# The values' product with the backward direction's weights moves from VectorE to GpSimd

**Profile.** How to read it: one execution, slowest core, us unless ns; L and a number is a source line. 1 busy time by engine, 2 the same in 40 slices (tenths; PEclk the granted TensorE clock), 3 DMA queues, 4 the chain that set the end, 5 groups by cost and what they waited for, 6 DMA issues and landing times.

```text
span 3029.5 us, 39264 instructions; the slowest of 8 cores (3023.8 to 3029.5 us)
## 1 busy us (share of the span) xinstructions
PE 2556.1 (84%) x13512; PEld 1232.2 (41%) x13512; DVE 1291.4 (43%) x2888; ACT 770.0 (25%) x1563; POOL 206.0 (7%) x244
## 2 busy tenths in 40 slices
PE   3985859999996768999998584999999768599998
PEld 3443424444443433444445242444444433244444
DVE  2338734421226854432132883452122487444212
ACT  2401232431320132242041113234123012324311
POOL 1010000001001000000000100000100100000000
PEclk9985579999996558999998656999999755799999
DMA  8647615557347733645644761464545571145551
GB/s 144 95 126 131 104 24 71 84 84 98 46 70 165 128 60 46 85 74 79 88 62 73 172 112 35 63 90 70 77 67 84 138 120 43 28 71 76 84 84 56
DMA packets 221993, 258.05 MB, mean 85 GB/s; under 512 B 12904, under 2 KB 202344, under 8 KB 221800
## 3 DMA queue, kind: packets, MB, share of 16 engines
q0 software_dynamic: 207104, 227.69, 48.2%
q1 hardware_dynamic: 14696, 27.85, 2.9%
HBM read 436.99 MB, written 12.65 MB: 148 GB/s over the span
## 4 chain that ended last, share of the span: by engine, by line
PE 69%; DVE 17%; issue 9%; ACT 3%; DMA 1%; DVEq 1%; SPq 0%; ACTq 0%
PE psum L439 69%; DVE s_arena L910 2%; DVE s_Cst L907 2%; DVE s_ftile L907 2%; DVE s_Cd L907 1%; DVE s_p0t L907 1%; DVE s_ftile L910 1%; DVEq L51 1%; ACT s_u_fm L709 1%; ACT s_ftile L709 1%; DVE s_tmpb L907 1%; DVE s_rd L1155 1%; DVE s_vw_ext L907 1%; DVE s_dn L910 1%; DVE s_arena L907 1%
## 5 line engine op out<-in xcount | busy, mean ns | idle before, releaser
L439 PE MATMUL psum<-s_u_fm,s_wslot 128*128 128x512 bf16 x4352 | 986.3, 382 | 18.7 <-ACT s_u_fm L709 14.9
L439 PEld LDWEIGHTS psum<-s_u_fm,s_wslot 128*128 128x128 bf16 x4352 | 428.2, 99 | 542.2 <-issue 37.4
L439 PE MATMUL psum<-s_arena,s_wslot 128*128 128x512 bf16 x1792 | 413.6, 379 | 0.0
L439 PE MATMUL psum<-s_wslot,s_u_fm 128*128 128x512 bf16 x1280 | 292.0, 390 | 26.0 <-ACT s_u_fm L709 19.5
L910 DVE SCALAR_TENSOR_TENSOR s_x_fm<-psum,s_modfm,s_x_fm 128x512 f32<-128x512 f32 x128 | 96.1, 750 | 417.0 <-PE psum L439 416.8
L439 PEld LDWEIGHTS psum<-s_arena,s_wslot 128*128 128x128 bf16 x1792 | 175.3, 98 | 211.4
L439 PE MATMUL psum<-s_vw_ext,s_p0t 64*64 64x129 bf16 (+1 forms) x768 | 219.7, 334 | 32.0 <-ACT s_Cd_bf L709 32.0
L709 ACT ACTIVATE s_ftile<-psum 128x512 f32<-128x512 f32 x224 | 133.7, 597 | 387.5 <-PE psum L439 385.7
L709 ACT ACTIVATE s_tmpb<-psum 128x512 bf16<-128x512 f32 x256 | 152.0, 595 | 264.3 <-PE psum L439 263.7
L439 PEld LDWEIGHTS psum<-s_wslot,s_u_fm 128*128 128x128 bf16 x1280 | 127.3, 100 | 187.2 <-issue 45.3
L907 DVE TENSOR_TENSOR s_arena<-s_tmpb 128x512 bf16<-128x512 bf16 x192 | 81.6, 425 | 237.1 <-ACT s_tmpb L709 236.9
(11 more groups left out here) (127 smaller groups left out, 2225.2 us busy)
## 6 DMA issues: line engine op xcount, KB each, us to landing
s_wslot<-w_ff POOLq DMA_DIRECT2D x56, 1024.0 KB, 9.3
s_wslot<-w_in POOLq DMA_DIRECT2D x52, 1024.0 KB, 11.3
s_wslot<-w_ada POOLq DMA_DIRECT2D x48, 1024.0 KB, 11.1
s_wslot<-poolm POOLq DMA_DIRECT2D x32, 1024.0 KB, 8.6
s_wslot<-w_branch POOLq DMA_DIRECT2D x24, 512.0 KB, 12.1
s_cin<-cinit SPq DMA_DIRECT2D x32, 258.0 KB, 8.4
c_out<-s_Cfin SPq DMA_DIRECT2D x32, 258.0 KB, 8.2
s_wslot<-w_out POOLq DMA_DIRECT2D x8, 1024.0 KB, 13.6
```

The source lines that it names most:

```text
L439: return t_.matmul(out, lhsT=lhsT, rhs=rhs, start=start, stop=stop)
```

**Timings so far.**

- time, median of 3: 3111.67 us (3035.63 to 3271.51)
- profiled execution: 3031.01 us
- span of its slowest core, all cores: 3029.5 us, 3023.8 to 3029.5 us
- busy share PE / DVE / ACT / POOL: 84% / 43% / 25% / 7%
- chain that ended last: PE / DVE / issue / ACT: 69% / 17% / 9% / 3%
- weight loads (`w_ff`, `w_in`, `w_ada`, `poolm`) from issue to landing, median: 9.3, 11.3, 11.1, 8.6 us
- mean granted TensorE clock of that core: 0.857

**Task.**

```python
w_state = jnp.exp(bL[:, None, :] - b + ic - m_new[:, None, :])
decay = jnp.exp(bL + m - m_new)
C_new = decay[..., None, None] * C + jnp.einsum('bsh,bshd,bshe->bhde', w_state, kc, vc)
...
h_f, Cf, nf, mf = mlstm_scan(qh, kh, vh, i_f, logf_f, C0[:, 0], n0[:, 0], m0[:, 0])
...
h_b, Cb, nb, mb = mlstm_scan(flip(qh), flip(kh), flip(vh), flip(i_b), flip(logf_b), C0[:, 1], n0[:, 1], m0[:, 1])
```

**Change tried.** GpSimd does the product for the backward direction (heads 4 to 7 of `vw_ext`), and VectorE keeps the forward one and the column of weights. GpSimd's product stands in its queue behind the load of the fourth pooling block and ahead of all further loads of the layer. The readers of `vw_ext`, and the writers of `y_a` over `v_tm`, wait for both engines.

```diff
--- before.py
+++ after.py
@@ -253,7 +253,7 @@
         d_m = sig("d_m", per=72)
         d_ms = sig("d_ms", per=8)
         d_dec, d_wst = sig("d_dec", per=2), sig("d_wst", per=8)
-        d_vw = sig("d_vw", per=3)
+        d_vw, g_vw = sig("d_vw", per=2), sig("g_vw", per=1)
         d_p0 = sig("d_p0", per=32)
         d_cs = sig("d_cs", per=6)
         d_cd, d_cu = sig("d_cd", per=32), sig("d_cu", per=32)
@@ -563,7 +563,8 @@
                         m = mm(ps[:, hd * 128:(hd + 1) * 128], kf_fm[:, hd, tok(t)], q_fm[:, hd, tok(t)])
                     m.then_inc(p_s.sem, 1)
 
-                q.wait_ge(d_vw.at(l, 2))
+                q.wait_ge(d_vw.at(l, 1))
+                q.wait_ge(g_vw.at(l))
                 q.wait_ge(ev(l, "kt", 6))
                 q.wait_ge(ev(l, "kt", 7))
                 q.wait_ge(d_p0.at(l, 31))
@@ -1080,15 +1083,15 @@
                 q.wait_ge(a_wst.at(l, 0))
                 q.wait_ge(ev(l, "v", 6))
                 q.wait_ge(ev(l, "v", 7))
-                for dr in range(2):
-                    tt(vw_ext[:, :, dr * 4:dr * 4 + 4, 0:128], v_tm[:].rearrange("p t (h e) -> p t h e", h=4),
-                       wst[:, :, dr * 4:dr * 4 + 4].unsqueeze(3).to_broadcast([128, NT, 4, 128]), ALU.mult).then_inc(d_vw.sem, 1)
+                tt(vw_ext[:, :, 0:4, 0:128], v_tm[:].rearrange("p t (h e) -> p t h e", h=4),
+                   wst[:, :, 0:4].unsqueeze(3).to_broadcast([128, NT, 4, 128]), ALU.mult).then_inc(d_vw.sem, 1)
                 copy(vw_ext[:, :, :, 128], wst[:]).then_inc(d_vw.sem, 1)
                 for k, (al, ng) in enumerate(units[:4]):
                     q.wait_ge(p_ada.at(l, k))
                     ada_evac(al, ng, bank("adag", l)[:, 4 * k:4 * k + 4])
                 copies(l, "d", p_d, gh(d_fm))
                 q.wait_ge(d_vw.at(l, 1))
+                q.wait_ge(g_vw.at(l))
                 copies(l, "ya", p_ya, gh(y_a), lambda i: pscale[:, l, i // 2:i // 2 + 1])
                 q.wait_ge(p_ya.at(l, 7))
                 for t in range(NT):
@@ -1296,6 +1299,14 @@
                 if l:
                     q.wait_ge(p_sgu.at(l - 1, 7))
                 g_.dma_start(out=wsgu[:].rearrange("p g q -> p (g q)"), in_=w_sguT[l]).then_inc(wsgu_ld.sem, 16)
+                load_to(("pool", l, 1, 1))
+                q.wait_ge(a_wst.at(l, 0))
+                q.wait_ge(ev(l, "v", 6))
+                q.wait_ge(ev(l, "v", 7))
+                if l == 0:
+                    q.wait_ge(d_init.pre(0))
+                g_.tensor_tensor(out=vw_ext[:, :, 4:8, 0:128], in0=v_tm[:].rearrange("p t (h e) -> p t h e", h=4),
+                                 in1=wst[:, :, 4:8].unsqueeze(3).to_broadcast([128, NT, 4, 128]), op=ALU.mult).then_inc(g_vw.sem, 1)
                 load_to(("ff2", l, 3, 1))
```

**After the run.** Run time went up by 2.0%.

With the product on GpSimd the kernel took 3092.92 us, median of 4 executions (3091.18 to 3348.7). The ratio to the kernel before is 1.0196, 95% interval [1.0182, 1.0211]: slower by 1.96%, and since the interval takes in 2%, whether it is slower by more than that stays open. Some executions of either kernel were lengthened on one die or both by a lower TensorE clock, whatever the kernel (before: 3031.61 to 3271.51 us); the ratio leaves them out, and about 3032 us is the undisturbed time of before, not the median of 3111.67.

What follows compares the result with a forecast made beforehand. VectorE was taken to set the pace where the change acts, with TensorE then waiting for held pooling loads: about 14 us a layer, 56 us over four, on 3035.6 us, with a tail upward; predicted 3100 us, range 3065 to 3165.

Steps and rivals of the forecast that it cites:

- the size of GpSimd's product: Product of the values moved to GpSimd: put at 8.8 us, twice VectorE's 4.42 us, bounds 4.42 to 13.3 us.
- the base from which the forecast was reckoned: Time of the kernel before: 3035.6 us, its lowest measured time, supported by the profiled 3031.0 us.
- That TensorE would wait for late pooling loads: Before the last pooling tiles: four loads queued behind GpSimd's product go out together near 974.2; last tile ends near 993, against 980.7.
- the 4.4 us taken off VectorE: One product of 4.42 us leaves VectorE; alone that would give about 4.4 us in each of four layers, 18 us in all.
- a few us if both engines slow each other: While VectorE and GpSimd both compute: a few us more per layer, on top of 12 us, giving about 14 us.
- 19 us (974.2 to 993): Second layer: four loads, 4 MB, need 13 us beyond a start of some 3 us; last lands near 990, tile ends near 993.
- A layer was put at 14 us later: Each layer: 12 us later, 8 to 17 us within the bounds, plus a few us; about 14 us, 56 us over four layers.
- a tail: Whole kernel: an upward tail on the 56 us over four layers, its size not stated in the prediction.
- The strongest way to the other side: GpSimd as fast as VectorE, loads land in 9 us each; a layer loses 5 us, time near 3055 us; within 2% had 0.37.
- The chance of 0.60 for slower by over 2%: Whole kernel: slower by over 2% 0.60, within 2% 0.37, faster by over 2% 0.03.

Runs made afterwards that it cites:

- the run in which GpSimd began 0.08 us ahead of VectorE: The changed kernel with all pooling loads ahead of GpSimd's product, and VectorE's copy of the weights' column moved ahead of its own product; ratio 1.0012, median 3040.16 us.
- the four kernels that had both: The change (1.0196); it with all pooling loads first (1.0033); that with the column copied first (1.0012); the change with half of GpSimd's product back on VectorE (1.0169).

**Why the prediction was right in its mechanism and wrong in its figures.**

The main cause of the slowdown is the place of the product in GpSimd's queue, not the product. Four pooling loads of 1 MB each had gone out while VectorE was still at its chain of small gate operations. Now they stood behind GpSimd's wait for that chain and behind its product, and went out 11.3 us after the products began. From their issue to the masks of the scores it takes about 23 us, where the kernel before needed 18 to 19 us from the products on. With the product left on GpSimd and these loads put ahead of it the kernel took 1.0033 times the time of before; with no arithmetic on GpSimd and only its queue held until VectorE had done both products it took 1.019 times, against 1.0196 for the change. With that hold ended already where the products begin it took 3051.6 us against 3032.2 us: 17 of the 64 us that the four layers lost between products and masks come from loads that are held until then, and the rest from the 11.3 us after that. Two steps of the prediction failed: the size of GpSimd's product, which was taken to run beside VectorE's, and the base from which the forecast was reckoned.

- That TensorE would wait for late pooling loads, and that this outweighs the 4.4 us taken off VectorE: right. TensorE's idle time put down to these loads went from 10.0 us to 142.8 us.
- The GpSimd product, put at 8.8 us (4.4 to 13.3): it measured 11.28 us. This is the term of the sum that was mis-sized. It was taken for a slower engine at work beside VectorE. In the run in which GpSimd began 0.08 us ahead of VectorE its product took 7.07 us and VectorE's 11.28 instead of 4.42; in the change it is the same 7 us of work behind 4.4 us in which it stood for VectorE's product. The pair takes 11.3 us in either order. The prediction had "a few us if both engines slow each other", which was the right place and a vague price. The Trainium skill, "SBUF — State Buffer", "Who interferes with whom", says that a VectorE instruction with two SBUF inputs and a GpSimd instruction that reads SBUF exclude each other for the whole instruction, and that the order of issue decides who waits. The traces agree in both orders (4.42 and 11.28, 7.07 and 11.28), and by that rule no overlap should have been counted at all.
- The 4.4 us taken off VectorE in each layer: they were not there to be had. With all pooling loads ahead of the product VectorE came to its next work 11.3 us after the products began, against 8.8 us before, since its copy of the column of weights, right behind its own product, took 7.13 us instead of 0.30. The four layers lost 7.9 us between product and masks where the prediction, without the hold, had put a gain of 18 us.
- From the issue of the loads to the end of the last pooling tile the prediction had 19 us (974.2 to 993); it measured 20.2 us (992.39 to 1012.62).
- A layer was put at 14 us later, 56 us in all; it was 15.3 to 16.5 us, 63.6 us in all, and 61.0 us by the spans. That the time of 3092.92 us came within 7 us of the forecast of 3100 is in part luck: the sum itself gave 3035.6 + 56 = 3091.6 us, from a base 3.6 us above the undisturbed 3032 us, and the 8.4 us added for a tail stood for no mechanism. The base and the tail more than made up for the 5 us that the layers were put too low.
- The strongest way to the other side, a product as fast as VectorE's and loads that land in 9 us each: neither held. The product took 11.28 us, and the loads landed 12.1 us after their issue in the median.
- The base is the step that failed in the forecast as a ratio. 3100 us was reckoned from the lowest of three measured times, 3035.6 us, which makes 1.021, and 1.0196 was measured. The stated time before was a median of 3111.67 us, and against that the same 3100 us reads as slightly faster; against the median of 3073.65 us of four executions it reads as a loss of 0.9%, where 1.96% was measured. A forecast in us needs one base for the time and for the change, and the text did not carry the ratio that it meant.
- The chance of 0.60 for slower by over 2% leaned on a value at the edge: 56 us are 1.8% of 3035.6, the tail was added on top, and the result, 1.96% with an interval of 1.82 to 2.11%, lies on the line.

**What to carry to other kernels.**

A wait or a product put into the queue of an engine that issues loads also holds the loads behind it: put arithmetic behind the loads that can already go, and ask when the first load behind it is needed. Here the same product cost 2% ahead of four loads and 0.3% behind them. And before a two-input product is shared between VectorE and GpSimd, count the pair as one after the other: here 4.4 + 7.07 us stood against 8.76 us on VectorE alone, so even with the loads out of the way there was nothing to win.

**What the runs showed of the hardware that was not expected.**

- Two-input products of SBUF tiles on VectorE and GpSimd gained nothing from running at the same time in any of the four kernels that had both. A start 0.02 to 0.09 us earlier decided which of them took its own time and which 11.3 us.
- VectorE's copy of 64 columns from f32 to bf16 in SBUF, 0.30 us by itself, took 7.13 us when it stood behind VectorE's product while GpSimd's was under way, and ended with it. VectorE's next instructions, which read PSUM, came at that end or after it in each run, so whether GpSimd would have held them up as well was not seen.
- GpSimd, when it began first, took 7.07 us for 4096 columns of bf16 times f32 weights that are broadcast, 1.6 times VectorE's 4.42 us, and not twice.
